# Final RMS norm of a mixture-of-experts layer run inside the experts' block, its weight row loaded ahead and its first two token tiles loaded singly

### What does this kernel compute?

```python
def rms_norm(x, g):
    xf = x.astype(jnp.float32)
    y = xf * lax.rsqrt(jnp.mean(xf * xf, axis=-1, keepdims=True) + EPS)
    return y.astype(x.dtype) * g

# in expert_choice_moe, for each expert's 128 tokens idx:
    y = jnp.einsum('becf,efd->becd', hid, w_e_down) * vals[..., None].astype(u.dtype)
    return jnp.zeros_like(u).at[bidx, idx].add(y)

# in trunk_layer, then at the end of reference:
    new_hx = new_hx + g2x * expert_choice_moe(vx, w_router, w_e_gate, w_e_up, w_e_down)
    return rms_norm(hx, final_g)
```

### What does the change do?

The final block is gone as a block of its own, and its instructions follow the experts' instructions on each engine. Its buffers are slots of the experts' weight ring `w_raw`: slot 0 takes the weight row, slot 1 the squares that are thrown away, and slots 2 to 5 the eight token tiles. The weight row is loaded once slot 0's last tail split is done. The token tiles are loaded once the last tail split is done and the sixteenth scatter has landed, in five transfers instead of four: tile 0, tile 1, and three pairs. On VectorE the mean of tile i+1 now stands ahead of the scaling of tile i.

```diff
--- before.py
+++ after.py
@@ -1779,6 +1779,12 @@
         h_head = sb("h_head", [P, KT, P], F32R)
         h_tail = sb("h_tail", [P, KT, P], F32R)
         rows = sb("rows", [P, D])
+        sumsq = sb("sumsq", [P, NT])
+        meansq = sb("meansq", [P, NT])
+        neghalf = sb("neghalf", [P, NT])
+        rstd = sb("rstd", [P, NT])
+        gain, junk = w_raw[:, 0, 0, :], w_raw[:, 1, 0, :]
+        hx = [w_raw[:, 2 + i // 2, i % 2, :] for i in range(NT)]
         ps_g = psum("gate", [P, FF])
         ps_u = psum("up", [P, FF])
         ps_y = psum("down", [P, D])
@@ -1808,6 +1814,14 @@
         v_x = Steps(ctx, nc, "e_v_x", ["mod", "tail"])
         v_h = Steps(ctx, nc, "e_v_h", ["tail"])
         v_y = Steps(ctx, nc, "e_v_y", ["rows"])
+        GROUPS = [(0, 1), (1, 2), (2, 4), (4, 6), (6, 8)]
+        s_in = [sem(f"hx_landed{i}") for i in range(len(GROUPS))]
+        s_gain = sem("gain_landed")
+        s_out = sem("out_stored")
+        act_sq = sem("act_square")
+        v_mean = sem("v_mean")
+        v_out = sem("v_out")
+        pool_rstd = sem("pool_rstd")
 
         ident, gates, scale2, shift2 = keep["ident"], keep["gates"], keep["scale2"], keep["shift2"]
 
@@ -1876,11 +1890,24 @@
                         load(e - 1, name, s_d[n])
 
             iterations(sp, body)
+            sp.wait_ge(v_gu.sem, v_gu.after(NE - 1, GU[-2]))
+            sp.dma_start(gain, dram["final_g"].rearrange("(a d) -> a d", a=1).broadcast_to([P, D])).then_inc(s_gain, 16)
+            sp.wait_ge(v_d.sem, v_d.after(NE - 1, DN[-1]))
+            sp.wait_ge(s_add, 16 * NE)
+            for (lo, hi), landed in zip(GROUPS, s_in):
+                src = dram["acc"][lo * P:hi * P, :].rearrange("(t p) d -> p t d", p=P)
+                dst = hx[lo].unsqueeze(1) if hi - lo == 1 else w_raw[:, 2 + lo // 2, :, :]
+                sp.dma_start(dst, src).then_inc(landed, 16)
+            for i in range(NT):
+                sp.wait_ge(v_out, i + 1)
+                sp.dma_start(dram["out"][0, i * P:(i + 1) * P, :], hx[i]).then_inc(s_out, 16)
+            sp.wait_ge(s_out, 16 * NT)
 
         @block.gpsimd
         def _(pool):
             pool.memset(zero_u[:], 0).then_inc(pool_set, 1)
-            pool.wait_ge(pool_set, 1)
+            pool.memset(neghalf[:], -0.5).then_inc(pool_set, 1)
+            pool.wait_ge(pool_set, 2)
 
             for n, name in enumerate(GU[:SPLIT]):
                 pool.wait_ge(act_gu.sem, act_gu.after(0, name))
@@ -1916,7 +1943,9 @@
 
             gather(0)
             iterations(pool, body)
-            pool.wait_ge(s_add, 16 * NE)
+            for i in range(NT):
+                pool.wait_ge(v_mean, i + 1)
+                pool.tensor_tensor(rstd[:, i:i + 1], meansq[:, i:i + 1], neghalf[:, i:i + 1], ALU.pow).then_inc(pool_rstd, 1)
 
         @block.tensor
         def _(pe):
@@ -2041,6 +2070,12 @@
                         tokens(e + 1)
 
             iterations(act, body)
+            act.wait_ge(v_gu.sem, v_gu.after(NE - 1, GU[-1]))
+            for i in range(NT):
+                act.wait_ge(s_in[[lo <= i < hi for lo, hi in GROUPS].index(True)], 16)
+                if i:
+                    act.wait_ge(act_sq, i)
+                act.activation(junk, hx[i], ACT.Square, accum_out=sumsq[:, i:i + 1]).then_inc(act_sq, 1)
 
         @block.vector
         def _(v):
@@ -2150,80 +2185,21 @@
 
             iterations(v, body)
 
-
-def phase_final(nc, dram):
-
-    with ExitStack() as ctx:
-        def sb(name, shape, dt=F32):
-            return ctx.enter_context(nc.sbuf_tensor("f_" + name, shape, dt))
-
-        def sem(name):
-            return ctx.enter_context(nc.semaphore("f_" + name))
-
-        hx = sb("hx", [P, NT, D])
-        gain = sb("gain", [P, D])
-        junk = sb("junk", [P, D])
-        sumsq = sb("sumsq", [P, NT])
-        meansq = sb("meansq", [P, NT])
-        neghalf = sb("neghalf", [P, NT])
-        rstd = sb("rstd", [P, NT])
-        s_in = [sem(f"hx_landed{i}") for i in range(NT // 2)]
-        s_gain = sem("gain_landed")
-        s_out = sem("out_stored")
-        act_sq = sem("act_square")
-        v_mean = sem("v_mean")
-        v_out = sem("v_out")
-        pool_set = sem("pool_set")
-        pool_rstd = sem("pool_rstd")
-
-        block = ctx.enter_context(nc.Block())
-
-        @block.sync
-        def _(sp):
-            for i in range(NT // 2):
-                src = dram["acc"][2 * i * P:2 * (i + 1) * P, :].rearrange("(t p) d -> p t d", p=P)
-                sp.dma_start(hx[:, 2 * i:2 * i + 2, :], src).then_inc(s_in[i], 16)
-                if i == 0:
-                    sp.dma_start(gain[:], dram["final_g"].rearrange("(a d) -> a d", a=1).broadcast_to([P, D])).then_inc(s_gain, 16)
-            for i in range(NT):
-                sp.wait_ge(v_out, i + 1)
-                sp.dma_start(dram["out"][0, i * P:(i + 1) * P, :], hx[:, i, :]).then_inc(s_out, 16)
-            sp.wait_ge(s_out, 16 * NT)
-
-        @block.gpsimd
-        def _(pool):
-            pool.memset(neghalf[:], -0.5).then_inc(pool_set, 1)
-            pool.wait_ge(pool_set, 1)
-            for i in range(NT):
-                pool.wait_ge(v_mean, i + 1)
-                pool.tensor_tensor(rstd[:, i:i + 1], meansq[:, i:i + 1], neghalf[:, i:i + 1], ALU.pow).then_inc(pool_rstd, 1)
-
-        @block.scalar
-        def _(act):
-            for i in range(NT):
-                act.wait_ge(s_in[i // 2], 16)
-                if i:
-                    act.wait_ge(act_sq, i)
-                act.activation(junk[:], hx[:, i, :], ACT.Square, accum_out=sumsq[:, i:i + 1]).then_inc(act_sq, 1)
-
-        @block.vector
-        def _(v):
             def mean(i):
                 v.wait_ge(act_sq, i + 1)
                 v.tensor_scalar(meansq[:, i:i + 1], sumsq[:, i:i + 1], 1.0 / D, EPS, ALU.mult, ALU.add).then_inc(v_mean, 1)
 
-            def scaled(i):
+            def normed(i):
                 v.wait_ge(pool_rstd, i + 1)
-                v.scalar_tensor_tensor(out=hx[:, i, :], in0=hx[:, i, :], scalar=rstd[:, i:i + 1], in1=gain[:],
+                v.scalar_tensor_tensor(out=hx[i], in0=hx[i], scalar=rstd[:, i:i + 1], in1=gain,
                                        op0=ALU.mult, op1=ALU.mult).then_inc(v_out, 1)
 
             v.wait_ge(s_gain, 16)
+            mean(0)
             for i in range(NT):
-                mean(i)
-                if i >= 2:
-                    scaled(i - 2)
-            scaled(NT - 2)
-            scaled(NT - 1)
+                if i + 1 < NT:
+                    mean(i + 1)
+                normed(i)
...
@@ -2264,7 +2240,6 @@
             phase_merge(nc, dram, keep, y, weighed, probs_t)
             phase_project(nc, dram, keep, y, weighed, probs_t, early)
         phase_experts(nc, dram, keep, probs_t, early)
-        phase_final(nc, dram)
```

### What did one profiled run look like?

One profiled execution on the slowest core, in us unless ns is written; L12 is line 12 of the kernel. 1 busy time (PEld: TensorE's weight loads), 2 busy tenths in 40 slices (PEclk: granted clock), 3 DMA queues, 4 the chain that ended last, 5 costly groups with the idle time before them and its releaser, 6 DMA issues. The chain is left out here.

```text
span 1995.1 us, 30600 instructions
## 1 busy us (share of the span) xinstructions
PE 1781.9 (89%) x11747; PEld 1475.1 (74%) x11747; DVE 1309.2 (66%) x1416; ACT 755.8 (38%) x915; POOL 655.9 (33%) x389
## 2 busy tenths in 40 slices
PE   5999999999999999999959979934899999999982
PEld 3788777878788787878747858833788787878872
DVE  5770036465564747465538874585899999999983
ACT  4110112223231323322220004441777777777762
POOL 2353342434251514334324410023042332423322
PEclk9999999999999999999989989966999999999996
DMA  8323310101010101111148753242999999999985
GB/s 301 108 84 105 104 43 22 42 25 50 26 42 21 47 16 47 30 33 50 41 147 270 241 197 124 103 185 69 386 379 380 391 374 391 384 382 389 376 311 200
DMA packets 172991, 345.02 MB, mean 173 GB/s; under 512 B 9128, under 2 KB 99981, under 8 KB 172815
## 3 DMA queue, kind: packets, MB, share of 16 engines
q1 hardware_dynamic: 160980, 304.39, 42.0%
q0 software_dynamic: 4608, 16.78, 3.3%
q10 hardware_dynamic: 7354, 23.19, 3.1%
HBM read 308.68 MB, written 35.65 MB: 173 GB/s over the span
## 5 line engine op out<-in xcount | busy, mean ns | idle before, releaser
L2085 DVE TENSOR_TENSOR e_w_tail<-e_w_raw,e_w_head 128x2048 fp32r<-128x2048 f32 x122 | 272.6, 2286 | 9.2 <-ACT e_w_head L1998 9.2
L1998 ACT ACTIVATE e_w_head<-e_w_raw 128x2048 fp32r<-128x2048 f32 x128 | 236.2, 1904 | 16.5 <-DMA e_w_raw<-in_w_e_gate 8.4
L86 PE MATMUL h_ps_z<-ux_head,h_w_head 128*128 128x512 f32 (+1 forms) x560 | 209.4, 374 | 0.0
L88 PE MATMUL h_ps_z<-ux_head,h_w_tail 128*128 128x512 f32 (+1 forms) x560 | 204.7, 366 | 0.0
L87 PE MATMUL h_ps_z<-ux_tail,h_w_head 128*128 128x512 f32 (+1 forms) x560 | 204.7, 366 | 0.0
L1907 POOL TENSOR_TENSOR e_settled<-e_zero_u 128x1 uint32<-128x1 uint32 x16 | 122.6, 7665 | 235.0 <-DVE e_rows L2124 235.0
L86 PE MATMUL h_ps_z<-ux_head,first_head 128*128 128x512 f32 (+1 forms) x352 | 135.4, 385 | 19.4 <-POOL h_w_tail L765 14.5
L2090 DVE TENSOR_TENSOR e_w_tail<-e_w_raw,e_w_head 128x2048 fp32r<-128x2048 f32 x64 | 143.7, 2288 | 8.2 <-ACT e_w_head L2004 8.2
L763 POOL TENSOR_TENSOR h_w_head<-h_w_raw,h_zeros 128x512 fp32r<-128x512 f32 x54 | 58.5, 1083 | 239.0 <-PE h_ps_z L88 235.2
L88 PE MATMUL h_ps_z<-ux_head,first_tail 128*128 128x512 f32 (+1 forms) x352 | 131.3, 373 | 0.0
L87 PE MATMUL h_ps_z<-ux_tail,first_head 128*128 128x512 f32 (+1 forms) x352 | 131.1, 373 | 0.0
(11 more groups left out here) (303 smaller groups left out, 4346.3 us busy)
## 6 DMA issues: line engine op xcount, KB each, us to landing
e_w_raw<-in_w_e_gate SPq DMA_DIRECT2D x64, 1024.0 KB, 9.9
e_w_raw<-in_w_e_up SPq DMA_DIRECT2D x64, 1024.0 KB, 7.3
e_w_raw<-in_w_e_down SPq DMA_DIRECT2D x64, 1024.0 KB, 7.1
m_w_mod<-in_w_mod SPq DMA_DIRECT2D x16, 1024.0 KB, 5.6
h_w_raw<-in_w_in SPq DMA_DIRECT2D x54, 256.0 KB, 2.9
first_raw<-in_w_in SPq DMA_DIRECT2D x36, 256.0 KB, 2.9
wmod<-in_w_mod SPq DMA_DIRECT2D x8, 1024.0 KB, 9.7
m_gate<-scr_gates SPq DMA_DIRECT2D x16, 512.0 KB, 4.4
```

The source lines that it names most:

```text
L86: pe.matmul(out, w[0], x[0], start=start, stop=False)
L88: return pe.matmul(out, w[1], x[0], start=False, stop=stop)
L1998: act.activation(w_head[:, n % SPLIT], w_raw[:, n % RAW], ACT.Copy).then_inc(act_gu.sem, 1)
L2085: v.tensor_tensor(w_tail[:, n % SPLIT], w_raw[:, n % RAW], w_head[:, n % SPLIT].bitcast(F32), ALU.subtract).then_inc(v_gu.sem, 1)
```

### What were the times without the change?

| what | value |
| --- | --- |
| time, median of 3 | 1991.55 us (1990.95 to 1995.58) |
| the profiled execution, its own time | 1997.21 us |
| its span | 1995.1 us |
| busy over the span: PE, DVE, ACT, POOL | 89%, 66%, 38%, 33% |
| DMA queue q1 (hardware) | 304.39 MB, 42.0% of 16 engines' time |
| chain that ended last | 22 pieces, from 1970.42 us on |
| in it: scalings on DVE; a load of `acc` | 0.4% of the span; 0.4% |

### What was expected?

A gap in which nothing moves, then the DMA engines, were taken to bound the kernel where the change acts. Saving 3.0 us at the barrier and 1.9 us in the closing part, 4.9 us in all, gave 1986.6 us, range 1984.2 to 1989.6.

### Faster or slower?

The edit hardly moved the run time (-0.19%).

The ratio of the time after to the time before is 0.9981, with a 95% interval of 0.9973 to 0.9989. On the 1991.55 us of before that is 3.8 us less, about 1987.8 us, and the interval runs from 2.2 to 5.4 us. The later pool of runs has medians of 1990.37 us (after, 20 runs) and 1993.22 us (before, 20 runs), 2.9 us apart, which lies inside that interval. Runs of one kernel spread over 9 us, so the parts of the change are compared in what follows by their traces too.

A forecast was written before the change was run, and what follows sets the result against it.

The forecast's parts named there:

- The barrier: Between the experts' block and the closing normalisation: holds the first load 3.1 us after the scatter lands; removal saves about 3.0 us.
- The closing part: The normalisation, from its first load to the end, 24.6 us before: taken as bound by DMA transfers at 420 GB/s.
- The size of the closing part: Closing normalisation: 8.39 MB need 20.0 us, with both ends 22.4 us; put at 22.7 us, so 1.9 us saved.
- The early stores: In the closing normalisation: stores that start earlier share the DMA engines with the loads and delay the last pair.
- the case that was feared most: Closing normalisation: early stores make the last pair's serial chain of some 8 us begin 5 us later, giving 1992 us.
- The single first tiles: Start of the normalisation: with VectorE's new order, they start the first scaling some 4 us earlier, but little is collected.
- The weight row: Its 0.52 MB move from the closing normalisation into the end of the experts, where the DMA engines are mostly idle.

### Why the prediction held in its mechanism, and which term of it was off

- **The barrier** was forecast to hold the first load 3.1 us behind the last scatter's landing, on the path that sets the end, and its removal to give 3.0 us. That held. The first load came 9.2 us after the last scatter-add's issue before and 6.3 us after it in the changed kernel. With the barrier put back alone, the kernel took as long as before (ratio 1.0001, 0.9991 to 1.0012), and the load came at 9.2 us again. With nothing but the barrier removed, the load came at 6.2 us and the kernel took 2.2 us less than before (0.2 to 4.0). This is the main cause of the measured 3.8 us (2.2 to 5.4): about 3 us of it are the barrier.
- **The closing part**, from the first load to the end, was called bound by the DMA engines at about 420 GB/s. That held for its second half: there the rate was 419 GB/s before and after, and with half of the scaling taken off VectorE the part took 25.0 us and no less, and the queue waited 5.1 us for the last stores instead of 3.7. The order of VectorE's work is not what ends the changed kernel, by one profile. In the first half the rate fell below that, which is the next point.
- **The size of the closing part** is the step that failed. "22.7 us, so 1.9 us saved" came out as 24.2 us, 0.4 us saved. The sum took 8.39 MB at 420 GB/s without a break, 20.0 us, with 2.4 us for the two ends and 0.3 us on top. The ends took some 2.7 us (1.24 to the first byte, 1.43 from the last). What the sum had at nothing is the loss of rate: in the first twelve microseconds after the first load there were stretches at 369, 189, 302, 369 and 325 GB/s, and these shortfalls add up to some 1.5 us. I had read the rate of the last ten microseconds as that of the whole part, though the kernel before showed 340 and 280 GB/s once among its first loads. The same sum for the kernel before, 8.9 MB in 21.2 us and 2.4 us of ends, gives 23.6 us where 24.6 was measured: 1.0 us was missing before anything was changed, and the start alone took 1.8 us there where 1.3 was put down.
- **The early stores** were said to delay the last pair of tiles, by 5 us in the case that was feared most. That case did not come: the last pair landed 13.8 us after the first load, against 14.3 us in the kernel before, which also had the weight row to load in that time.
- **The single first tiles** were said to collect little, since earlier stores only share the DMA engines. They seem to cost a little: with four pairs instead and all else as changed, the closing part took 23.7 us instead of 24.2, the rate stayed at 417 to 425 GB/s where it had dropped, and that although the first scaling began 1.9 us later. The single tiles brought the first bytes 0.6 us sooner and then lost 1.3 us more of transfer time. This rests on one profile, against four with single tiles and the row ahead (24.2, 24.3, 24.6 and 25.0 us), while two profiles of the same closing work differ by 0.7 us; it is likely and not shown.
- **The weight row** was priced at its share of the stream, 0.52 MB or 1.25 us. Put back behind the second single tile it cost 2.2 us in one profile: more was lost in the drop of the rate, and VectorE, started late, let the DMA engines run short near the end. With the barrier in place the row, the single tiles and the new order together are worth nothing that the time shows (it could not show less than about 2 us), and the closing part took 24.6 us with them as without them.
- The predicted 4.9 us were 1.1 us too many against the measured 3.8 and lie inside its interval (2.2 to 5.4), which is too wide to confirm the 1.9 us of the closing part. By the traces the change gives 3.3 us from the last scatter's issue to the end. That the total came out near the forecast is owed to the barrier's 3 us, which were sized rightly, and not to the rest.

What stays open: why the rate drops some 4 us after the first load. It did so, more or less deeply, in the seven kernels in which a 0.5 MB transfer stood among the loads (the weight row or a single tile) and not in the one without. Whether the size does it, or the number of transfers (five or six against four), was not tried. The seven drops need not have one cause: in the deepest stretch of the changed kernel the DMA engines were half idle (share 0.49), while with the row behind the second single tile they were busy (0.89) and slow.

### What carries over to other kernels?

A barrier at which all engines meet cost 3 us here because the path that sets the end passed through it, and there it was worth removing on its own: look for the last landing before it and the first issue behind it. The part behind it was bound by transfers, and starting the compute sooner brought nothing that could be measured. For such a part, count its bytes, but read the rate from its first microseconds as well as from its best ones, and try the sum on the kernel before first: here it would have come out 1.0 us short. Be wary of splitting a load to get an early start.

### What did the runs show of the hardware?

- The barrier between two blocks took 3.1 us from the scatter's landing to the next load's issue, in the kernel before and in the one that had it put back. A wait on the semaphore alone took less than 0.1 us (landing at 1957.76 + 6.25 = 1964.01, issue at 1964.07).
- Loads and stores mixed ran at 419 GB/s for 10 to 12 us. The Trainium skill, "SBUF — State Buffer", section "The DMA setup-cost knee", gives 436 GB/s as the asymptote, the port limit on SBUF's side, and advises the largest single transfer; the traces come to 96% of that figure, and the one profile with four pairs instead of single tiles points the same way.
- Stores that were issued soon after the loads took longer to land. With the first store 7 us after the first load, the slowest store took 8.0 to 8.5 us to land (the changed kernel: 8.1); with the first store 9 to 10 us after it, 5.8 and 6.7 us; with the first store 12 us after it, 3.8 us before the change and 4.7 us with only the barrier gone. That these stores queue behind the loads is the likely reason and was not tested.
- GpSimd's power of 128x1 values took 0.57 us with VectorE idle and 1.51 us when VectorE was scaling a tile; with scalings of 0.74 us it took 0.99 us. By the Trainium skill, "SBUF — State Buffer", section "SBUF: two separate sides", VectorE with two SBUF inputs and a GpSimd instruction that reads SBUF share a port pair that one of them holds for a whole instruction. These durations agree: both slow powers start 0.16 to 0.17 us after VectorE's scaling and end 0.4 us after it ends. The wait for the power leaves VectorE idle for 0.38 us three times in the changed kernel, where VectorE forms each mean only one tile ahead of the scaling; this idle time costs nothing there, since halving the scalings did not shorten the closing part.

The durations of the power in the timelines, in the changed kernel (where a scaling starts at 1969.82 and takes 1.28 us) and then in the one with halved scalings:

```profile
1969.18 0.57 POOL L1948 TENSOR_TENSOR e_rstd<-e_meansq,e_neghalf 128x1 f32<-128x1 f32 x1 [9.87 <-DVE e_meansq L2190]
...
1969.99 1.51 POOL L1948 TENSOR_TENSOR e_rstd<-e_meansq,e_neghalf 128x1 f32<-128x1 f32 x1 [0.24 <-DVE e_meansq L2190]
```

```profile
1981.46 0.74 DVE L2194 SCALAR_TENSOR_TENSOR e_w_raw<-e_w_raw,e_rstd 128x512 f32<-128x512 f32 x1
1981.62 0.99 POOL L1948 TENSOR_TENSOR e_rstd<-e_meansq,e_neghalf 128x1 f32<-128x1 f32 x1 [0.25 <-DVE e_meansq L2190]
```
